# Position adds of the latent tiles: from GpSimd in blocks to VectorE, one per step

## The edit

The function `pos` moves from GpSimd's program to VectorE's, and all who wait for it (ScalarE's squares `sq`, the second add of tile 3 in `down`) wait for VectorE's semaphore. GpSimd had the eight adds of a tile in blocks, two to eight per step. VectorE has one per step, in steps 12 to 19, each behind the whole work of the step before and ahead of the product `h` of its own step; tile 0 has four in each of two pieces of the start, and the second adds of tile 3 stand in steps 15 to 22.

```diff
--- before.py
+++ after.py
@@ -1010,7 +1010,7 @@
                             si(1, t, j)
                         if 10 <= j < 14:
                             for m in (2 * j - 20, 2 * j - 19):
-                                sq(1, 0, m, X2, ("po", "pos", 0, 0, m))
+                                sq(1, 0, m, X2, ("ve", "pos", 0, 0, m))
                         if 18 <= j < 22:
                             for m in (2 * j - 36, 2 * j - 35):
                                 mo(1, 0, m, ZB, ("pe", "mod", 1))
@@ -1029,7 +1029,7 @@
                     rs(2, 8)
                     rs(2, 9)
                 if 12 <= s < 20:
-                    sq(1, t + 1, s - 12, xf(t + 1), ("po", "pos", t + 1, 0, s - 12))
+                    sq(1, t + 1, s - 12, xf(t + 1), ("ve", "pos", t + 1, 0, s - 12))
                 if 25 <= s < 29:
                     for m in (2 * s - 50, 2 * s - 49):
                         mo(1, t + 1, m, (YG, ZB, YG)[t], ("pe", "u", 1, 9, 21) if t == 0 else ("sp", "shm", t - 1))
@@ -1130,7 +1130,7 @@
                             else:
                                 mo(2, p, m, HM, ("pe", "cv", p - 1, 7), ("sp", "shm", p - 1) if p > 3 else ("sp", "hm", 2))
                     if 12 <= s < 20 and t < 7:
-                        sq(1, t + 1, s - 12, XG[(t + 1) % 2], ("po", "pos", t + 1, 0, s - 12))
+                        sq(1, t + 1, s - 12, XG[(t + 1) % 2], ("ve", "pos", t + 1, 0, s - 12))
                     if s == 25 and t < 7:
                         rs(1, t + 1)
                     if s - 1 in FCV:
@@ -1380,6 +1380,16 @@
                 q.wait_ge(*ac.by("rs", "f", t))
                 stt(x[:, m, :], x[:, m, :], vt(R_NF + m), RS[rsr.at(("f", t))][:], ALU.mult, ALU.mult, "fy", t, m)
 
+            def pos(t, again, m, x, *key):
+                q.wait_ge(*sp.by(*key))
+                q.wait_ge(*ac.by("sin"))
+                v = x[:, m, :].rearrange("p (a b) -> p a b", b=64)
+                if m < 4:
+                    tab = TAB[:, m, 8 * t:8 * t + 8].unsqueeze(2).broadcast_to([128, 8, 64])
+                else:
+                    tab = TAB[:, m - 4, :].unsqueeze(1).broadcast_to([128, 8, 64])
+                tt(v, v, tab, ALU.add, "pos", t, again, m)
+
             def taps(t, c):
                 xc = ub("XC", t, c)[0]
                 b = bank("cv", t, c)
@@ -1647,6 +1657,9 @@
                 elif kind == "gu1":
                     for t in (8, 9):
                         h(1, t, 2 * i)
+                    if i in (4, 5):
+                        for m in range(4 * i - 16, 4 * i - 12):
+                            pos(0, 0, m, X2, "x", 0)
                     if 9 <= i < 11:
                         for m in (4 * i - 36, 4 * i - 35):
                             ap(1, 0, m, X2)
@@ -1675,6 +1688,8 @@
                 if 3 <= z < 7:
                     for u, m in n2step(n2, s - 3):
                         ap(2, u, m, xf(u))
+                if 12 <= s < 20:
+                    pos(t + 1, 0, s - 12, xf(t + 1), "x", t + 1)
                 if s == 22:
                     ab(1, t + 1)
                 if 25 <= s < 29:
@@ -1753,6 +1768,10 @@
                                 ap(3, u, m, XG[u - 8])
                             else:
                                 ap(2, p, m, xf(p))
+                    if 12 <= s < 20 and t < 7:
+                        pos(t + 1, 0, s - 12, XG[(t + 1) % 2], "x", t + 1)
+                    if 15 <= s < 23 and t == 3:
+                        pos(3, 1, s - 15, XG[1], "xr", 3)
                     if s == 23 and t < 7:
                         ab(1, t + 1)
                     if 25 <= s < 29 and t < 7:
@@ -1765,7 +1784,7 @@
                     if s < NJ:
                         h(1, t, s, *([("ve", "fa", 9, 7), ("aq", "xc", 1, 6), ("aq", "xc", 1, 7)] if t == 3 else []))
                     else:
-                        down(1, t, s - NJ, xf(t), *([("po", "pos", 3, 1, s - NJ)] if t == 3 else []))
+                        down(1, t, s - NJ, xf(t), *([("ve", "pos", 3, 1, s - NJ)] if t == 3 else []))
                     if s in FEX:
                         for c in FEX[s]:
                             bb(p, c, 0)
@@ -1948,16 +1967,6 @@
                 c = 3 * (k - 1) * 8 + m
                 e.tensor_scalar(out=out[:, m, :], in0=x, scalar1=NS[:, co(t), k - 1, m:m + 1], scalar2=MOD[:, co(t), c:c + 1], op0=ALU.mult, op1=ALU.add).then_inc(*po.did("mo", k, t, m))
 
-            def pos(t, again, m, x, *key):
-                q.wait_ge(*sp.by(*key))
-                q.wait_ge(*ac.by("sin"))
-                v = x[:, m, :].rearrange("p (a b) -> p a b", b=64)
-                if m < 4:
-                    tab = TAB[:, m, 8 * t:8 * t + 8].unsqueeze(2).broadcast_to([128, 8, 64])
-                else:
-                    tab = TAB[:, m - 4, :].unsqueeze(1).broadcast_to([128, 8, 64])
-                e.tensor_tensor(out=v, in0=v, in1=tab, op=ALU.add).then_inc(*po.did("pos", t, again, m))
-
             def rp(t, n):
                 r = 4 * (t % 2) + n
                 q.wait_ge(*ve.by("e1"))
@@ -2006,8 +2015,6 @@
                     keep(kind, i)
                 if kind == "gu1":
                     for m in range(8):
-                        if i == 4:
-                            pos(0, 0, m, X2, "x", 0)
                         if i == 5 + m // 4:
                             ad(1, 0, m)
                 elif kind == "wd1" and i > 0:
@@ -2030,10 +2037,6 @@
                 if t > 0 and 4 <= s < 8:
                     for m in (2 * s - 8, 2 * s - 7):
                         na(2, t - 1, m, (ZB, YG)[t - 1])
-                if (9 if t == 0 else 11) <= s < (13 if t == 0 else 15):
-                    for m in range(8):
-                        if m // 2 == s - (9 if t == 0 else 11):
-                            pos(t + 1, 0, m, xf(t + 1), "x", t + 1)
                 if 12 <= s < 20:
                     ad(1, t + 1, s - 12)
                 if s > NJ:
@@ -2075,13 +2078,8 @@
                         ahead("mod", 16 + (s - 22) // 2)
                     if t == 7 and s in (27, 28):
                         cast("gu2", s - 27)
-                    if 8 <= s < 12 and t < 7:
-                        for m in (2 * s - 16, 2 * s - 15):
-                            pos(t + 1, 0, m, XG[(t + 1) % 2], "x", t + 1)
                     if 12 <= s < 20 and t < 7:
                         ad(1, t + 1, s - 12)
-                    if 13 <= s < 21 and t == 3:
-                        pos(3, 1, s - 13, XG[1], "xr", 3)
                     if s > NJ:
                         ad(2, t, s - NJ - 1)
                     if s in FSC:
```

## The program it belongs to

```python
D_MODEL, GRID_W, D_FF = 1024, 64, 2816

def grid_pos_embed(n_tokens, dtype):
    rows = n_tokens // GRID_W
    t = jnp.arange(rows * GRID_W)
    r = (t // GRID_W).astype(jnp.float32)
    col = (t % GRID_W).astype(jnp.float32)
    q = D_MODEL // 4
    freqs = 1.0 / (10000.0 ** (jnp.arange(q, dtype=jnp.float32) / q))
    ang_r, ang_c = r[:, None] * freqs, col[:, None] * freqs
    return jnp.concatenate([jnp.sin(ang_r), jnp.cos(ang_r), jnp.sin(ang_c), jnp.cos(ang_c)], axis=-1)

def swiglu(x, w_gate, w_up, w_down):
    return (jax.nn.silu(x @ w_gate) * (x @ w_up)) @ w_down

def trunk_layer(x, cond, h0_f, h0_b, p):
    ...
    x = x + 0.5 * g1 * swiglu(modulate(x, p['norm1'], sh1, sc1), p['ff1_gate'], p['ff1_up'], p['ff1_down'])
    y, hf, hb = mixer(modulate(x, p['norm2'], sh2, sc2), h0_f, h0_b, p)   # conv, two scans, gMLP, merge
    x = x + g2 * y
    x = x + 0.5 * g3 * swiglu(modulate(x, p['norm3'], sh3, sc3), p['ff2_gate'], p['ff2_up'], p['ff2_down'])
    return x, hf, hb

xs = x_sample + grid_pos_embed(4096, x_sample.dtype)[None]   # latent tokens only
```

## Where the time went without the edit

| | |
|---|---|
| median of 3 runs | 3846.13 us (3843.97 to 4046.34) |
| the profiled execution | 3867.11 us, span 3865.6 us |
| TensorE busy | 3721.8 us, 96% |
| VectorE busy | 2049.6 us, 53% |
| ScalarE busy | 1877.4 us, 49% |
| GpSimd busy | 627.0 us, 16% |
| share of TensorE in the chain that ended last | 85% |
| position adds | 72 on GpSimd, median 1.15 to 1.25 us, between 117 and 1,520 us |

### One profiled run, no edit

How to read it: one execution, slowest core, us unless ns; L and a number is a source line. 1 busy time by engine, 2 the same in 40 slices (tenths; PEclk the granted TensorE clock), 3 DMA queues, 4 the chain that set the end, 5 groups by cost and what they waited for, 6 DMA issues and landing times.

```text
span 3865.6 us, 54869 instructions; the slowest of 8 cores (3830.5 to 3865.6 us)
## 1 busy us (share of the span) xinstructions
PE 3721.8 (96%) x17769; PEld 1698.2 (44%) x17769; DVE 2049.6 (53%) x3127; ACT 1877.4 (49%) x2897; POOL 627.0 (16%) x649
## 2 busy tenths in 40 slices
PE   5999998999999999999999999999999999999999
PEld 2444433444444444444444444444444444444445
DVE  4542775676575766663644454544445444544532
ACT  5124665566556666654642534436264453634431
POOL 1211242311222222110020011110111101011010
PEclk9999998999999999999999999999999999999999
DMA  9978778656688666668565645555554555546543
GB/s 310 297 220 237 177 180 193 167 196 158 206 255 254 216 207 228 223 178 222 128 204 197 228 159 210 179 191 191 192 200 164 190 190 188 212 158 221 175 155 131
DMA packets 129926, 772.06 MB, mean 200 GB/s; under 512 B 15632, under 2 KB 18864, under 8 KB 68656
## 3 DMA queue, kind: packets, MB, share of 16 engines
q1 hardware_dynamic: 89696, 629.84, 48.6%
q0 software_dynamic: 22672, 107.25, 12.5%
q10 hardware_dynamic: 17280, 31.46, 2.7%
HBM read 683.27 MB, written 141.58 MB: 213 GB/s over the span
## 4 chain that ended last, share of the span: by engine, by line
PE 85%; DMA 5%; DVE 4%; issue 2%; ACT 2%; POOL 1%; DVEq 0%; ACTq 0%; SPq 0%; POOLq 0%
PE PS L421 34%; PE PS L375 29%; PE PS L459 18%; PE PS L559 3%; PE PS L468 1%; DMA STQ<-w_gu 1%; DMA EWX<-s_wx 1%; DMA WR<-s_gu 1%; DMA WR<-s_wd 1%; ACT L815 1%; DMA XG<-xin 0%; DMA XG<-XA 0%; PE PS L531 0%; DVE ZBB L1304 0%; DMA HFS<-FTI 0%
## 5 line engine op out<-in xcount | busy, mean ns | idle before, releaser
L421 PE MATMUL PS<-XM,WR 128*128 128x512 bf16 x5248 | 1181.8, 384 | 14.8 <-ACT XM L815 3.7
L421 PEld LDWEIGHTS PS<-XM,WR 128*128 128x128 bf16 x5248 | 517.3, 99 | 651.0 <-issue 68.1
L459 PE MATMUL PS<-H,WR 128*128 128x512 bf16 x3344 | 746.2, 385 | 15.8 <-DMA WR<-s_wd 13.5
L815 ACT ACTIVATE TMP<-PS 128x512 f32<-128x512 f32 x640 | 377.9, 597 | 778.8 <-PE PS L421 409.1
L1295 DVE TENSOR_TENSOR H<-TMP,PS 128x512 bf16<-128x512 f32 x440 | 298.8, 685 | 696.3 <-PE PS L421 376.7
L375 PE MATMUL PS<-HM,WR 128*128 128x512 bf16 x2304 | 533.7, 380 | 3.7 <-DVE MXC L1304 3.2
L1939 POOL TENSOR_TENSOR RS<-RS,SQT 128x512 f32<-128x512 f32 x228 | 320.5, 1406 | 1235.3 <-ACT SQT L815 1175.0
L459 PEld LDWEIGHTS PS<-H,WR 128*128 128x128 bf16 x3344 | 330.7, 99 | 423.7 <-issue 61.8
L815 ACT ACT_TABLE_LOAD x228 | 292.5, 1283 | 112.0 <-PE PS L375 41.2
L1304 DVE SCALAR_TENSOR_TENSOR XG<-PS,GH,XG 128x512 f32<-128x512 f32 (+1 forms) x232 | 168.5, 731 | 333.2 <-PE PS L459 234.2
L375 PEld LDWEIGHTS PS<-HM,WR 128*128 128x128 bf16 x2304 | 224.0, 98 | 266.7 <-issue 13.3
(11 more groups left out here) (214 smaller groups left out, 3780.2 us busy)
## 6 DMA issues: line engine op xcount, KB each, us to landing
WR<-s_gu SPq DMA_DIRECT2D x176, 1024.0 KB, 6.4
WR<-s_wd SPq DMA_DIRECT2D x128, 704.0 KB, 4.8
WR<-s_f SPq DMA_DIRECT2D x68, 1024.0 KB, 5.0
STQ<-w_gu SPq DMA_DIRECT2D x22, 1024.0 KB, 13.9
XG<-XA SPq DMA_DIRECT2D x10, 2048.0 KB, 10.1
XG<-xin SPq DMA_DIRECT2D x9, 2048.0 KB, 14.3
WR<-s_wv SPq DMA_DIRECT2D x18, 1024.0 KB, 5.5
WR<-s_wu SPq DMA_DIRECT2D x18, 1024.0 KB, 5.5
```

The costliest lines, as they stand in the source:

```text
L421: ins = e.matmul(b, lhsT=v[:, a, kc, jj * 128:(jj + 1) * 128], rhs=xm[:, kc, :], start=kc == 0, stop=kc == 7)
L459: ins = e.matmul(b, lhsT=p[:, j * 128:(j + 1) * 128], rhs=h[:, j, :], start=j == 0, stop=j == NJ - 1)
L815: e.activation(out=out, in_=in_, func=func, **kw).then_inc(*ac.did(*key))
```

## Measured

Change in run time: +1.8%.

The changed kernel takes 3919.53 us (median of 6 runs, lowest 3907.61) against 3845.05 us before. The ratio of comparable runs is 1.0181, with a 95% interval of 1.0155 to 1.0207: 1.8% slower, some 70 us.

The account below looks back on a forecast made before the run. TensorE, busy for 96% of the span and carrying the chain that ended last, was taken as the bound, so only its waits count. 3846 - 10 (collisions) - 2 (clock) + 3 (waiting squares) = 3837 us, range 3820 to 3856 us.

Parts of the forecast that it names:

- That nothing would change in the later tiles, since TensorE has no gap there: Around the later tiles' adds TensorE is busy 40.00 of 40.00 us at full clock, so no effect was expected.
- The charge of 3 us for squares that wait for an add queued behind VectorE's whole step: ScalarE's squares wait for adds queued behind VectorE's previous step, and the late load still holds both engines: 3 us lost.
- The strongest way to the other side, 22 us: ScalarE and VectorE in lockstep, PSUM banks full, TensorE losing about 0.4 us in 56 steps: 3868 us; no own chance.
- 10 us back from collisions with GpSimd in tiles 0 to 2: Two thirds of TensorE's 15.5 us of waits for ZXCB in tiles 0 to 2 go with the block collisions: 10 us.
- 2 us from the clock: A further gain of 2 us from the clock, behind shorter gaps in tiles 0 to 2.
- An add of 0.69 us on VectorE, in place of about as much time lost in collisions: One add of about 0.69 us per step, eight per tile: VectorE's 5.5 us replace about as much lost time, spread out.

## Afterwards

### Why the prediction was wrong

Forecast were 3837 us, in a range of 3820 to 3856, a small gain, with a chance of 0.94 for within 2%; measured were 3919.53 us, 1.8% slower (interval 1.6 to 2.1%, so whether it is within 2% is open).

**The cause.** In steps 12 to 19 of a tile ScalarE squares a slice of the next tile as its first act, and the SiLU, the evacuation of the convolution from PSUM and the gates stand behind that square. The change makes the square wait for an add that stands behind all that VectorE had to do in the step before. ScalarE then can't start a step before VectorE has ended the last one, and VectorE's step in turn needs ScalarE's results: they take turns instead of overlapping. On one core ScalarE waited 155 us for adds before its squares (13 us before the change). With GpSimd still doing every add, and the squares only made to wait for a useless 0.15 us operation in VectorE's place in line, the kernel was 1.37% slower, 53 us. With the same adds on VectorE and nobody waiting for them it was 0.56% slower, 22 us. The two make 75 us, near the 70 measured. Leaving the adds on VectorE and squaring one step later brought the whole down to 0.35%.

**That nothing would change in the later tiles, since TensorE has no gap there: the step that failed most.** A stretch of 40.00 us with TensorE busy for 40.00 says that nothing waits now. It doesn't say how much later its suppliers may be. Tiles 4 to 6 went from between 132 and 134 us to 147 us each, 43 of the 64 us by which the feed-forward stretches grew. Before, ScalarE could begin a step while VectorE still had the scan of the step before ahead of it: in the step looked at, the square started 1.22 us after ScalarE's last operations on the decay, and 3.84 us after them with the change. This lead is what the change took.

**The charge of 3 us for squares that wait for an add queued behind VectorE's whole step: the mechanism was named, its size was wrong by a factor of some 18 (53 us).** I took the wait for the late load, one wait of 9.25 us, as the measure. The wait that counts is that of every step: on the third core 42 squares waited 133 us for the add, 3.2 us each, and ScalarE passed it on.

**The strongest way to the other side, 22 us: right way, too small.** The forecast had named as its rival that ScalarE and VectorE fall into lockstep and the PSUM banks fill, at 0.4 us in each of 56 steps. That is what happened; it was set aside in favour of the 3 us. Measured are 53 us for the tie alone, 0.95 us per step, and 70 with the work, 1.25 us.

**10 us back from collisions with GpSimd in tiles 0 to 2, and 2 us from the clock: the collision went, the gain did not come.** The forecast put TensorE's wait of 7.08 us for ZXCB (the convolved input of the gates) down to a pair of VectorE operations that a GpSimd block made 1.6 us longer. After the change this pair took 1.28 us for 2.92, and the wait was still 6.49 us; with the squares one step later besides, the wait in the same place was 3.55 us. So half of it is there without the collision and without the tie. Ahead of it ScalarE stood for the late load of the next tile in all three traces (9.25, 9.6 and 6.7 us); that this makes the rest is likely and not shown. The longest of VectorE's decay operations fell from 5.48 to 1.76 us on the sixth core, and all waits for ZXCB there went from 19.0 to 21.2 us. With the squares a step later they are 16.1 us (11.5 for 15.5 on the third core), so the relief seems to be worth 3 to 4 us of that wait, not 10. Tiles 0 to 2, where the gain was looked for, took 2.6, 6.8 and 8.2 us more. The clock gave nothing back: in tiles 4 to 6 on the sixth core it went from 1.00 to 0.98 once TensorE had gaps, and TensorE was busy 8.4 us longer.

**An add of 0.69 us on VectorE, in place of about as much time lost in collisions: right.** It took 0.68 us, against 1.15 to 1.25 us on GpSimd, and VectorE's busy time did not grow. The Trainium skill, page "GPSIMD Engine Reference", section "Engine selection", puts an elementwise operation with two inputs on GpSimd at about twice VectorE's time; the medians of the trace are 1.8 times apart at the most. The faster engine made the kernel slower all the same.

### What to carry to other kernels

Before work moves to another engine, ask who waits for it and what stands ahead of it in the new engine's list. An operation that another engine awaits brings the whole line ahead of it along: here 0.15 us tied in the wrong place cost 53 us, and 0.68 us of untied work in the same places 22. If it must move, put it ahead of the long work, or let its reader come one step later; and read slack from how far a supplier runs ahead, not from the absence of gaps on the engine that it feeds.

### What was not expected of the hardware

Before the change, VectorE did not merely slow down beside GpSimd's adds, it seems that it could be held for a whole block of them. On the third core in tile 0:

```profile
391.71 4.93 POOL L1959 TENSOR_TENSOR XG<-XG,TAB 128x512 f32<-128x512 f32 x4
391.72 6.08 DVE L1304 SCALAR_TENSOR_TENSOR ZBB<-ZTH 128x512 f32<-128x512 f32 x2 [0.41 <-ACT ZTH L815]
```

Two operations that take 1.28 us alone took 6.08 us, one of them 5.48 us, near the 4.93 us of four GpSimd adds and the time of one operation of its own; in tile 2 a pair beside such a block took 2.92 us. So operations seem to have been held for about one add there and for all four here; what decides between the two was not tried. The Trainium skill, page "SBUF — State Buffer", section "SBUF: two separate sides", says that a VectorE operation with two inputs in SBUF and a GpSimd operation that reads SBUF share a pair of ports under a lock: whichever starts first holds it for its whole instruction, and the other is blocked. A VectorE operation held for one add of about 1.25 us agrees with the pair of 2.92 us; in the pair of 6.08 us, if the lock is the cause, it passed from one GpSimd add to the next, which was not tested.

Also not expected: tiles 4 to 6 take the same time on every core after the change (146.7 to 147.1 us in 23 of 24 cases, 148.0 in one), while before they spread from 131.7 to 135.8 us. The spread before goes with the clock: in tiles 5 and 6 the four cores with a granted clock of 1.00 took 131.7 us and the four with 0.97 to 0.99 took 132.6 to 135.5 us. After the change all eight cores have 0.97 or 0.98 in these tiles.
